# Dense attention with the exponentials as stationary operand

### What is the reference?

```python
def block_fn(args):
    i, qi = args
    tq = i * Q_BLOCK + jnp.arange(Q_BLOCK, dtype=jnp.int32)
    logits = jnp.einsum('bqhd,bkhd->bhqk', qi, k).astype(jnp.float32) * scale
    logits = jnp.where((kpos[None, :] <= tq[:, None])[None, None], logits, -jnp.inf)
    p = jax.nn.softmax(logits, axis=-1)
    out = jnp.einsum('bhqk,bkhd->bqhd', p, v.astype(jnp.float32))
    return out.astype(q.dtype)
```

### Which lines change?

The value product of the dense heads swaps its operands. Each 128x128 block of exponentials becomes the weights, and the 65 columns of values and ones are streamed, one matmul per query block. The output then has the queries on partitions with the sum as the 65th column. VectorE inverts four sums and multiplies four blocks straight from PSUM, half an accumulator at a time, to bf16; the lower half is done as soon as its last key block is in. Every two heads, eight 128x128 transposes into a score pair and one copy by VectorE bring queries back along the row. The copy, the DMA round trip and the GpSimd multiplication stay for the dilated heads alone, which have three SBUF buffers for it in place of four.

```diff
@@ value product, TensorE @@
-                        for lo, hi in halves(i0):
-                            stop = last or (lo < 4 and n == lo_last[M])
-                            mm = e.matmul(ot[0:65, lo * 128:hi * 128], lhsT=head_buf(load)["V"][:, n, :],
-                                          rhs=pf[:, lo * 128:hi * 128], start=first, stop=stop)
+                        for i in range(i0, 8):
+                            if first and i % 4 == 0:
+                                if ready and ready[0] == "q":
+                                    q.wait_ge(oq_done, ready[1] - 1 + i // 4)
+                                else:
+                                    pair_ready(q, ready)
+                            mm = e.matmul(ot[:, i * 128:i * 128 + 65], lhsT=pf[:, i * 128:(i + 1) * 128],
+                                          rhs=head_buf(load)["V"][:, n, :], start=first and i % 4 == 0,
+                                          stop=last or (i < 4 and n == lo_last[M]))
                         mm.then_inc(pv_done, 1)
+                elif k == "tq":
+                    _, t, p, ready = t
+                    pair_ready(q, ready)
+                    q.wait_ge(oq_done, 4 * t + 4)
+                    pst = ps[2 * p].bitcast(BF16)
+                    for i in range(8):
+                        mm = e.transpose(pst[:, i * 128:(i + 1) * 128], obq3[t % 2][:, i, :], ident)
+                    mm.then_inc(tq_full, 1)
@@ VectorE @@
+                elif k == "oq":
+                    _, b, half, g, p = t
+                    q.wait_ge(pv_done, g + 1)
+                    q.wait_ge(oq_done, 2 * b + half - 1)
+                    if b >= 4:
+                        q.wait_ge(tq_full, b // 2 - 1)
+                    src = r3(pairs[p], 128)[:, 4 * half:4 * half + 4, :]
+                    e.reciprocal(out=small[:, 8 + 4 * half:12 + 4 * half], in_=src[:, :, 64]).then_inc(rr_done, 1)
+                    q.wait_ge(rr_done, 2 * b + half + 1)
+                    e.tensor_tensor(out=obq3[b // 2 % 2][:, 4 * half:4 * half + 4, (b % 2) * 64:(b % 2) * 64 + 64],
+                                    in0=src[:, :, 0:64],
+                                    in1=small[:, 8 + 4 * half:12 + 4 * half].unsqueeze(2).to_broadcast([128, 4, 64]),
+                                    op=ALU.mult).then_inc(oq_done, 1)
+                elif k == "tc":
+                    _, n, p = t
+                    q.wait_ge(tq_full, n + 1)
+                    e.tensor_copy(out=mixB3[:, n % 4, (n // 4) * 1024:(n // 4 + 1) * 1024],
+                                  in_=ps[2 * p].bitcast(BF16)).then_inc(tq_done, 1)
@@ order @@
+    def turn_back(end):
+        t = O.nth("tq")
+        p = 3 if end else SPB[turns["b"] % len(SPB)]
+        turns["b"] += 1
+        ready = last_use.get(p)
+        last_use[p] = ("t", t + 1)
+        O.add("tq", t, p, ready)
+        O.later(1 if end else 2, lambda: O.add("tc", t, p))
+        if kind == "b" and (last or unit[0] == lo_last[M]):
+            O.add("oq", fi[f], int(last), k, p)
+        if last and kind == "b":
+            end = k == len(groups) - 1
+            if h % 2:
+                O.later(1 if end else 3, lambda: turn_back(end))
-                O.later(1 if end else 10 if kind == "b" else 5, lambda: O.add("rc", d))
-                O.later(3 if end else 18 if kind == "b" else 14, lambda: O.add("fm", kind, d, M, h))
@@ output projection, TensorE @@
-                q.wait_ge(fm_done, 2 * n_div if i >= 8 else 2 * (n_div - 8))
+                q.wait_ge(fm_done, 2 * n_div)
+                q.wait_ge(tq_done, 8 if i >= 8 else 4)
```

More of the change, by code:

```diff
@@ L287 @@
 FAR = ((0, 16), (1, 80))
+lo_last = [block(8 * M + 3, 1) for M in range(2)]
 def units_b(M):
@@ L310, in order_attention @@
     turns = {"b": 0, "n": 0, "f": 0}
+    fi = {}
+    for kind, load, M, h, f, unit, first, last in groups:
+        if first:
+            fi[f] = O.nth("fb" if kind == "b" else "fa")
+    def turn_back(end):
[6 more added lines that the diff above has]
+        O.later(1 if end else 2, lambda: O.add("tc", t, p))
     def score(k):
@@ L332, in value @@
             free_for[f] = (p, last_use.get(p))
-            last_use[p] = ("o", f + 1)
+            last_use[p] = ("q", 2 * fi[f] + 2) if kind == "b" else ("o", fi[f] + 1)
         p, ready = free_for[f]
@@ L336, in value @@
             O.add("PV", kind, k, load, M, h, f, unit, first, last, p, ready)
[L337 to L343, removed]
-                O.later(1 if end else 10 if kind == "b" else 5, lambda: O.add("rc", d))
-                O.later(3 if end else 18 if kind == "b" else 14, lambda: O.add("fm", kind, d, M, h))
+        if kind == "b" and (last or unit[0] == lo_last[M]):
[4 more added lines that the diff above has]
+                O.later(1 if end else 3, lambda: turn_back(end))
+        elif last and kind == "f":
+            O.add("of", fi[f], k, p, M)
+        elif last:
+            d = O.nth("d")
+            O.add("oc", fi[f], k, p, M, d)
+            O.later(5, lambda: O.add("rc", d))
+            O.later(14, lambda: O.add("fm", d, M, h))
     score(0)
@@ L463, in build_program @@
     h1_d = scratch("h1_d", [NOWN, D], F32)
-    rd_d = scratch("rd_d", [32, 1024], F32)
+    rd_d = scratch("rd_d", [16, 1024], F32)
     O = Order()
@@ L477, in build_program @@
     NSTG = 6
-    NOSB = 4
+    NOSB = 3
     with contextlib.ExitStack() as es:
@@ L522, in build_program @@
         rb_bc = [sem(f"rb_bc{i}") for i in range(2)]
+        rr_done, oq_done, tq_full, tq_done = sem("rr_done"), sem("oq_done"), sem("tq_full"), sem("tq_done")
         w1_in = [sem(f"w1_in{g}") for g in range(8)]
@@ L627, in build_program @@
         osb = [A.f32(1024, parts=65) for _ in range(NOSB)]
+        obq3 = [r3(A.b16(1024), 128) for _ in range(2)]
         den_at = A.top
@@ L802, in pair_ready @@
             if ready:
-                q.wait_ge(e_done if ready[0] == "e" else oc_done, ready[1])
+                q.wait_ge({"e": e_done, "o": oc_done, "q": oq_done, "t": tq_done}[ready[0]], ready[1])
         def head_buf(load):
@@ L852, in pe_a @@
                     _, kind, g, load, M, h, f, unit, first, last, p, ready = t
-                    if first or kind == "f":
+                    if kind == "f" or first and kind == "n":
                         pair_ready(q, ready)
@@ L907, in pe_c @@
                 q.wait_ge(oc_done, n_out)
+                q.wait_ge(oq_done, 32)
                 q.wait_ge(hs_done, i + 1)
@@ L1300, in dve_a @@
                     e.tensor_copy(out=dst, in_=src).then_inc(oc_done, 1)
+                elif k == "oq":
[16 more added lines that the diff above has]
+                                  in_=ps[2 * p].bitcast(BF16)).then_inc(tq_done, 1)
                 elif k == "oc":
-                    _, kind, f, g, p, M, d = t
+                    _, f, g, p, M, d = t
                     q.wait_ge(pv_done, g + 1)
@@ L1306, in dve_a @@
                         q.wait_ge(den_in[(d - NOSB) % 2], 16 * ((d - NOSB) // 2 + 1))
[L1307 to L1320, removed]
+                    q.wait_ge(oc_done, f)
+                    i0 = 0 if M else 2
+                    if not M:
+                        e.tensor_copy(out=r3(osb[d % NOSB], 512)[:, :, 0:256], in_=r3(pairs[p][0:65, :], 512)[:, :, 0:256])
+                    for hd in range(2):
+                        cols = slice(hd * 512 + i0 * 128, hd * 512 + 512)
+                        far = Ofar3[:, hd, :].rearrange("p (r i a) -> p i r a", r=16, a=8)[:, 4 * M + i0:4 * M + 4]
+                        add = e.tensor_tensor(out=osb[d % NOSB][:, cols].rearrange("p (i r a) -> p i r a", r=16, a=8),
+                                              in0=pairs[p][0:65, cols].rearrange("p (i r a) -> p i r a", r=16, a=8),
+                                              in1=far, op=ALU.add)
+                    add.then_inc(oc_done, 1)
                 elif k == "rc":
@@ L1344, in dve_c @@
                     q.wait_ge(den_in[(n_div - 1) % 2], 16 * ((n_div + 1) // 2))
+                    q.wait_ge(tq_full, 8)
                 g3 = gcols[:, G_FFN:G_FFN + 8].unsqueeze(2).to_broadcast([128, 8, 128])
@@ L1443, in gp_finish @@
         def gp_finish(q, e, t):
-            _, kind, d, M, h = t
+            _, d, M, h = t
             q.wait_ge(rb_bc[d % 2], 16 * (d // 2 + 1))
@@ L1447, in gp_finish @@
                 hc = slice(half * 512, (half + 1) * 512)
[L1448 to L1451, removed]
+                dst = mixA3[half * 64:half * 64 + 64, h, M * 512:(M + 1) * 512]
                 q.wait_ge(fm_done, 2 * d + half)
@@ L1471, in gp_a @@
                     q.wait_ge(tp_done, pieces)
-                    if t[2] == n_div - 1:
-                        q.wait_ge(hs_done, rows_ahead)
                     gp_finish(q, e, t)
@@ L1514, in gp_c @@
                 q.wait_ge(h_rs, i + 1)
-                q.wait_ge(fm_done, 2 * n_div if i >= rows_ahead else 2 * (n_div - 1))
+                q.wait_ge(fm_done, 2 * n_div)
```

(3 more changed lines are left out.)

### What does the profiler show before the change?

How to read it: one execution, slowest core, us unless ns; L and a number is a source line. 1 busy time by engine, 2 the same in 40 slices (tenths; PEclk the granted TensorE clock), 3 DMA queues, 4 the chain that set the end, 5 groups by cost and what they waited for, 6 DMA issues and landing times.

```text
span 1472.9 us, 23222 instructions; the slowest of 8 cores (1456.0 to 1472.9 us)
## 1 busy us (share of the span) xinstructions
PE 1277.1 (87%) x7064; PEld 608.6 (41%) x7064; DVE 578.1 (39%) x1002; ACT 741.1 (50%) x1358; POOL 297.7 (20%) x320
## 2 busy tenths in 40 slices
PE   2868888888886777777689999998999999999998
PEld 2434444344442334444333333344444444444443
DVE  6425445544551144988621111155421421421420
ACT  3535655556555767656589999933310310310310
POOL 4142151152230131665230101132100000000000
PEclk9989999999997777877799999999999999999999
DMA  9963954855449753333458464479901002002001
GB/s 198 186 84 88 153 91 109 156 85 106 70 77 134 141 155 95 116 93 107 109 93 158 93 121 106 122 203 259 175 29 72 15 30 72 15 30 72 15 29 57
DMA packets 112534, 151.57 MB, mean 103 GB/s; under 512 B 40192, under 2 KB 84224, under 8 KB 111648
## 3 DMA queue, kind: packets, MB, share of 16 engines
q1 hardware_dynamic: 83136, 109.23, 32.8%
q0 software_dynamic: 29280, 40.87, 15.8%
HBM read 130.03 MB, written 45.96 MB: 119 GB/s over the span
## 4 chain that ended last, share of the span: by engine, by line
PE 70%; DVE 8%; ACT 7%; issue 6%; DMA 5%; SPq 2%; another core or an unknown queue 1%; DVEq 0%; ACTq 0%; POOL 0%; POOLq 0%
PE pp L921 15%; PE pp L931 15%; PE pp L848 9%; PE pp L883 8%; PE pp L715 4%; PE pp L902 4%; PE pp L701 4%; PE pp L723 3%; DMA arena<-arena 2%; DMA rd_d<-arena 2%; PE pp L787 2%; PE pp L861 2%; ACT arena L976 1%; ACT arena L980 1%; ACT arena L1062 1%
## 5 line engine op out<-in xcount | busy, mean ns | idle before, releaser
L1062 ACT ACTIVATE arena<-pp,arena 128x1024 bf16<-128x1024 f32 (+7 forms) x384 | 297.3, 928 | 57.5 <-PE pp L848 50.9
L1088 ACT ACTIVATE arena<-pp 128x512 f32<-128x512 f32 x128 | 76.5, 598 | 315.3 <-PE pp L921 313.6
L921 PE MATMUL pp<-arena 128*128 128x512 bf16 x1024 | 223.5, 381 | 0.0
L931 PE MATMUL pp<-arena 128*128 128x512 bf16 x1024 | 221.7, 379 | 0.0
L848 PE MATMUL pp<-arena 96*128 96x512 bf16 (+3 forms) x640 | 193.1, 371 | 32.1 <-DMA arena<-vb_d 11.5
L883 PE MATMUL pp<-arena 128*65 128x512 bf16 (+3 forms) x640 | 192.3, 369 | 27.2 <-DVE arena L1293 17.4
L1453 POOL TENSOR_TENSOR arena<-arena 64x512 bf16<-64x512 f32 x64 | 87.9, 1373 | 322.3 <-DMA arena<-rd_d 316.3
L921 PEld LDWEIGHTS pp<-arena 128*128 128x128 bf16 x1024 | 100.7, 98 | 121.9 <-issue 2.4
L931 PEld LDWEIGHTS pp<-arena 128*128 128x128 bf16 x1024 | 100.2, 98 | 120.8
L1357 DVE TENSOR_TENSOR arena<-arena 128x512 bf16<-128x512 f32 x128 | 88.6, 692 | 136.6 <-ACT arena L1088 136.6
L1293 DVE TENSOR_TENSOR arena<-arena 128x128 bf16<-128x128 bf16 x128 | 41.4, 329 | 196.8 <-ACT arena L1062 196.7
(11 more groups left out here) (151 smaller groups left out, 1465.5 us busy)
## 6 DMA issues: line engine op xcount, KB each, us to landing
arena<-xr SPq DMA_DIRECT2D x48, 512.0 KB, 8.3
arena<-w_ff POOLq DMA_DIRECT2D x16, 1024.0 KB, 15.2
arena<-rd_d SPq DMA_DIRECT2D x32, 256.0 KB, 3.6
h_d<-arena SPq DMA_DIRECT2D x16, 512.0 KB, 10.0
arena<-h_d SPq DMA_DIRECT2D x16, 512.0 KB, 3.5
out<-arena SPq DMA_DIRECT2D x16, 512.0 KB, 2.6
vf_d<-arena SPq DMA_DIRECT2D x128, 32.5 KB
va_d<-arena SPq DMA_DIRECT2D x8, 520.0 KB
```

The costliest lines, as they stand in the source:

```text
L921: mm = e.matmul(ps[b], lhsT=W13[:, kk, f * 128:(f + 1) * 128], rhs=hnT4[:, c, kk, :], start=(kk == 0), stop=(kk == 7))
L931: mm = e.matmul(ps[b], lhsT=hid3[:, f, j * 128:(j + 1) * 128], rhs=w2_rows(f)[:, half * 512:(half + 1) * 512], start=(f == 0), stop=(f == 31))
L1062: e.activation(out=pf[:, i0 * 128:1024], in_=pairs[p][:, i0 * 128:1024], func=AF.Exp, scale=rkB3[:, n, h:h + 1]).then_inc(e_done, 1)
L1088: e.activation(out=rl[n % 2], in_=ps[b], func=AF.Relu).then_inc(free[b], 1)
```

### What were the times without the change?

| | |
|---|---|
| median of 3 runs | 1470.37 us (1468.03 to 1471.74) |
| profiled execution, slowest core | span 1472.9 us |
| cores in that execution | 1456.0 to 1472.9 us |
| TensorE matmul busy | 1277.1 us (87%) |
| ScalarE busy | 741.1 us (50%) |
| VectorE busy | 578.1 us (39%) |
| GpSimd busy | 297.7 us (20%) |
| dense scores (L848) | 640 matmuls, 193.1 us |
| dense values (L883) | 640 matmuls, 192.3 us |
| dense exponentials (L1062) | 384 of them, of 128 to 1,024 columns (ScalarE 297.3 us) |
| GpSimd multiplications (L1453) | 64, of 64x512; 87.9 us |

### What was predicted before the run?

It took ScalarE to bound the second dense stage and TensorE at low clock to brake the first. Terms 8 + 3 + 3 - 4 gave about 10 us less: 1460 us, range 1441 to 1482, with 0.62 for faster.

### Did it help?

The kernel needs nearly the same time, 0.24% less.

The changed kernel took 1465.43 us (median of 20 runs) against 1468.83 us for the kernel before in runs beside it: a ratio of 0.9976, 95% interval 0.9967 to 0.9986, so 3.4 us faster.

A forecast was written before the change was run, and what follows sets the result against it.

The forecast's parts named there:

- A value product of 65 columns with fresh weights: Dense attention: each such matmul estimated at 30 ns, so eight take 0.24 us in place of 0.43 for two old ones.
- 8 us from the value product at the low clock: First dense stage: TensorE is the brake at low clock; shorter units save some 0.4 us each, 8 us over eight heads.
- 3 us in all from the hand-over of the accumulator: First dense stage: VectorE's 0.59 us hold on the next head's values shrinks as halves are released alone, saving 3 us.
- The waits for the diagonal mask: First dense stage: waits for this mask, 17.1 us, were claimed to stay as they were.
- bound by ScalarE: Second dense stage: ScalarE's exponentials set the pace, busy 19.63 of 20.00 us, and this bound stays.
- 3 us for hand-overs at the low clock: Second dense stage: a gain of 3 us at accumulator hand-overs when the clock is low.
- 4 us lost to the transposes and the stall at the end: Second dense stage: transposes back, one per two heads, borrow a score pair at about 1 us each; some 4 us with the stall.
- The strongest way to a slower kernel: Second dense stage: granted clock falls for half its time, 1.3 us units starve ScalarE, giving 1490 us; chance of slower 0.20.

### Why the prediction had the right sign and the wrong size

**Main cause of the measured outcome.** The forecast was about 10 us less, and 3.4 us came. The change made the first dense stage about 15 us shorter by itself and gave 13 us of that back through the timing of loads. The dense heads' multiplications on GpSimd, which the change removed, had each waited 3 to 15 us for a head's sums (on the core looked at), and the dilated heads' loads stood behind them in the same queue. Without them all 14 loads of 0.5 MB for the first two pairs of heads went out within 19 us, SyncE's transfers of the bias tables landed late, VectorE stood still for 12.3 to 19.0 us at the tables, and the masks behind it in its queue, then TensorE and ScalarE, waited too. With the loads held back by a wait on TensorE's progress, and nothing else changed, the kernel took 1452.65 us (ratio to before 0.9886) where the change alone took 1465.43 us (0.9976), and the first dense stage 94.9 us in place of 107.9. With the burst left in but the table building moved two heads later it took 1452.07 us. A burst put into the kernel before made it slower, 1481.3 us (1.0078), and the spacing put into it changed nothing that can be measured, 1469.2 us (0.9993). The gain of about 15 us has two parts: 7.6 us came with the dense heads' division chain leaving VectorE's queue, and the other 7.0 us with the swapped operands and the release by halves.

The Trainium skill says of VectorE and ScalarE, in "TensorE: Matmul & The Clock Gate", section "Architectural detail: the array is 16× 32×32, not 1× 128×128", that their queues are strict FIFO. The trace agrees: between 500.75 and 523.45 us VectorE did no mask, behind the wait for the tables and their copies, and TensorE waited 20.24 us for one.

The steps of the prediction, one by one:

- *A value product of 65 columns with fresh weights costs 30 ns.* Right: in the changed kernel eight last 0.40 us and one alone 0.19 us, so they start 30 ns apart at full clock, and TensorE's busy time for them fell from 192.3 to 134.9 us. The same page of the Trainium skill gives, under "Wait — 56ns, not 53.3ns?", columns divided by 2.4 GHz plus about 2.5 ns; worked out from that, an estimate of 29.6 ns for 65 columns. The trace agrees with its 30 ns. In the same page of the Trainium skill the section "Back-to-back issue gap" puts a stream of weight loads and matmuls of 128 columns at about 81 ns each; here the transposes back start (0.61 - 0.22) / 7 = 56 ns apart (eight of them last 0.61 us, one alone 0.22 us), and the measurement decides.
- *First dense stage: 8 us from the value product at the low clock and 3 us in all from the hand-over of the accumulator.* The sum of about 11 us was measured as 2.9 us. With the loads spaced the stage gained 14.6 to 15.9 us, against the kernel before with and without the same spacing. But only 7.0 us of that go with the value product and the hand-over, the two terms that the sum of 11 us had; the rest came from a term that the prediction didn't have. Of the hand-over the trace shows this much: TensorE's waits for VectorE's release in this stage were 3.3 to 5.7 us per core before and 2.2 to 2.6 us after. That the kernel came out faster at all, as forecast, is in part luck: a gain larger than forecast and a loss that wasn't foreseen nearly cancelled.
- *The waits for the diagonal mask, 17.1 us, stay.* This is the step that failed, twice over: the waits neither stayed nor were fixed. The forecast took the masks' lateness as a fixed cost, although VectorE was late because of what stood ahead of it: the inversion of a head's sums, waiting 8.1 to 15.4 us per core for a 4 KB transfer, and the table copies. The change removed the first: with only the division left out of the kernel before, loads spaced in both, the first dense stage took 101.9 us against 109.5. And it made the second worse, by the burst: the wait for masks grew to 22.1 us on the slowest core, 20.2 of them in one piece, and fell to 6.0 to 7.3 us per core with the loads spaced. That put the burst's cost, 13.0 us of the first dense stage (107.9 against 94.9 us), at nothing in the forecast: it never followed what stood behind the multiplications in GpSimd's queue.
- *Second dense stage: bound by ScalarE, so next to nothing gained; 3 us for hand-overs at the low clock, 4 us lost to the transposes and the stall at the end.* Nearly right: 213.2 became 211.5 us, where a stage 1 us longer was forecast, and ScalarE stays busy 29.0 to 29.6 of 30 us in most windows. The 4 us lost to the transposes don't show. ScalarE's waits for TensorE there went from 5.0 us (3.7 for scores and 1.3 for value products) to 3.7 us (0.3 and 3.4) on one core, and the only wait of the transposes for another engine above 0.3 us is 1.03 us ahead of the last ones. TensorE's waits for the hand-over, 4.2 us before on that core, are gone; no run says what each of these was worth.
- *The strongest way to a slower kernel: the granted clock falls in the second dense stage since TensorE has less to do, 1490 us.* It did not come: the clock there is 1.00 in most windows of 30 us and 0.94 in the others on the two cores looked at, no lower than before, with TensorE busy 24.71 of 30 us in place of 28.19 on the same core. In the first dense stage the clock even rose, from 0.82 in the kernel before to 0.94 in the changed kernel with the loads spaced, on the same core. In the changed kernel as it is it was 0.66 in the 30 us that hold VectorE's long wait.

### What carries over to other kernels?

These are rules of thumb from this one case. An engine off the critical path can be the pacer of everything queued behind its waits: before its work is removed, list what stands after each of its waits, transfers above all, and give those an explicit wait on the consumer's progress. Where an in-order engine serves a tight loop, a slow wait in its queue (a small transfer, a table that isn't needed yet) can be paid by the loop; move it to where its data has surely arrived. A wait "for the mask" is a question about what stood ahead of the mask, not a fixed cost.

### What did the runs show of the hardware?

In the burst not only the landing of a transfer got slower (on one core the loads of 0.5 MB took 9.2 to 16.3 us to land in the median of their kinds, and 4.8 to 5.2 us in the kernel before) but its issue: SyncE's timeline of the changed kernel, for two equal groups of eight table transfers, the first 3 us after the burst began and the second 9.6 us after:

```profile
485.90 5.83 SPq L1609 DMA_DIRECT2D arena<-uscr  x8
...
492.39 13.10 SPq L1609 DMA_DIRECT2D arena<-uscr  x8
```

The second group took 13.10 us to issue in place of 5.83, the longest single issue 4.2 us against a median of 0.61. In the kernel before, the longest such issue was 0.75 us on the three cores looked at; with a burst put into it, 5.4 to 6.4 us.

The masks on VectorE had a mean of 329 ns before and 252 ns after, with GpSimd's busy time down from 297.7 to 253.0 us; in the traces single masks of the kernel before last 0.4 to 1.4 us next to GpSimd's copies and multiplications, and 0.22 us elsewhere. In the kernel before without the dense heads' division, which keeps the old value product but has GpSimd busy only 254.8 us, the mean was 249 ns, so the swapped product isn't what made the masks shorter. That GpSimd's work is what stretches them is seen as this coincidence; no run isolates it.
